# The scaled rows of x for the norms: from products with a diagonal matrix on TensorE to products on VectorE and transposes

## The chip, the cores and the metric

The kernel runs on one core of a Trainium2 chip. It is written in Bass: every engine (PE is TensorE, DVE is VectorE, ACT is ScalarE, POOL is GpSimd, SP is SyncE) has its own program, in the order in which the code issues it, and semaphores tie the programs together. The metric is the device time of one execution, in microseconds (us). Three executions of the kernel before took 1192.93, 1194.34 and 1195.01 us; the median is 1194.34.

## The reference

One step of a model with 2 layers that share router and group structure. There are 384 tokens of 1024 channels: 128 context tokens, modulated by `c_ctx`, and 256 latent tokens, modulated by `c`. Each layer normalizes x twice, once ahead of the mixer (window attention and a convolution module, merged by gates) and once ahead of a mixture of 16 experts:

```python
def rms_norm(x, g):
    xf = x.astype(jnp.float32)
    y = xf * lax.rsqrt(jnp.mean(xf * xf, axis=-1, keepdims=True) + EPS)
    return (y * g.astype(jnp.float32)).astype(x.dtype)

def modulate(x, g, shift, scale):
    return rms_norm(x, g) * (1 + scale) + shift

def trunk_layer(x, cond, attend, p, w_router, router_bias):
    mod = jax.nn.silu(cond) @ p['w_ada'] + p['b_ada']
    sh1, sc1, g1, sh2, sc2, g2 = jnp.split(mod, 6, axis=-1)
    mix, k, v = mixer(modulate(x, p['norm1'], sh1, sc1), p, attend)
    x = x + g1 * mix
    h = modulate(x, p['norm2'], sh2, sc2)
    x = x + g2 * moe(h, w_router, router_bias, p['w_e_gate'], p['w_e_up'], p['w_e_down'])
    return x, k, v
```

So the result of `modulate` is needed four times: twice in each of the two layers. A last `rms_norm` ends the step and isn't touched here.

## The kernel before

**Tiles.** The 384 tokens are `NT = 3` tiles of `P = 128`. `x` (`x_tok` in the trace) holds them in SBUF with tokens on the partitions, 3 tiles of 128 x 1024, in fp32. The products that follow want the normed rows with channels on the partitions: `hT` for the mixer, `h2T` for the experts, 8 blocks of 128 channels by 384 tokens. So each of the four stages scales a row by the reciprocal of its root, turns it, and applies the modulation, which by then is one scale and one shift per partition.

**A stage.** For each tile, ACT squares both halves of 512 channels with a running sum and takes the root (`square_half`, line 1366, result `rms`). DVE's `root_out` (line 1890) waits for it, takes the reciprocal `rstd`, a 128x1 instruction, and writes `diag`, the identity matrix times `rstd`, 128x128 (line 1896). PE's `turn_x(stage, which, i, l)` (line 795) takes half of a tile: `i` runs from 0 to 5, the tile is `i // 2`, the half `i % 2`. It waits for the bank of PSUM and for `diag_r` of the tile, and issues four matmuls of 128x128, in each of which 128 columns of x are the weights and `diag` streams: the result is that block of x, turned and scaled. Then `modulate` writes the tile to `hT` or `h2T` out of PSUM, with scale and shift: ACT's (line 1380) the four blocks of the first half, DVE's (line 1898, instruction in line 1905) the four of the second half.

**The four stages and the order around them.**

- First stage of layer 0 (about 12 to 45 us): x comes from memory. PE turns tiles 0 and 1 among the products that compute the modulation (line 780, weights `w_ada`). DVE does its three `root_out` and then waits for the parameters that PE turns (lines 768 and 769) before it makes coefficients and modulates. Tile 2 is turned behind the first qkv product (line 907) of tile 0.
- Second stage of each layer (about 289 to 320 us, and 865 to 896 us): the output products (lines 1079 to 1081) give PSUM tiles of 128x512, which DVE multiplies by the gate and adds to x (`add_mixed`, lines 2219 and 2222). PE's order is: output products of tiles 0 and 1 for the second half of the channels, `turn_x` 0 and 1, output products of tile 2, `turn_x` 2 and 3, router logits of tile 0 (line 1107), `turn_x` 4 and 5, logits of tiles 1 and 2, then 24 transposes of `h2T` back to rows (line 1132, `pe.transpose` with the identity). Behind these, layer 0 has products for the next layer's modulation and layer 1 has ten filling matmuls (`stay_busy`), and then the ranks of the routed tokens, which need the router's choice. DVE's order is `add_mixed` 0 to 3, `root_out` of tile 0, `add_mixed` 4, `root_out` of tile 1, `modulate` of tile 0, `add_mixed` 5, `root_out` of tile 2, `modulate` of tiles 1 and 2, and then the routing on the logits.
- First stage of layer 1 (about 600 to 620 us): DVE adds the last expert's rows to x, tile by tile, with `root_out` in between (lines 2400 to 2429), and modulates all tiles behind that. PE has nothing else to do then; it turns tiles 0 and 1, and tile 2 behind the first qkv product, as in layer 0.

**Matmuls and records.** A matmul of fp32 data is two records on PE in the trace (and two weight loads); a transpose of fp32 data is one. Lines 853 and 820 to 823 are the experts' products; line 1961, DVE, scales the first rows that experts give back, straight from PSUM. Line 2138 is a DVE product in the attention, from SBUF to SBUF.

**Memory.** `mix` is a large buffer in SBUF that holds, one after the other, the mixer's gates and attention rows (`gates`, `attnT`) and the squares (`squared`, its first 512 columns).

Of the kernel before, what the change touches and what calls it, by code (L numbers as in the profile page):

```python
# [24 lines left out]
ALU = mybir.AluOpType  # L25
# [3 lines left out]
P = 128  # L29
D = 1024  # L30
KD = D // P
DEPTH = 2
TC, TL = 128, 256
T = TC + TL
NT = T // P
# [140 lines left out]
def build(nc, A):  # L176
    START, USES, MOE_AT = bank_table()
    ctx = ExitStack()
    with ctx:
        start_of = {}  # L180

        def sb(name, shape, dt=F32):
            start_of[name] = (nc.sbuf_base + 31) // 32 * 32
            return ctx.enter_context(nc.sbuf_tensor(name, shape, dt))

        def sem(name):
            return ctx.enter_context(nc.semaphore(name))
# [3 lines left out]
        x = sb("x_tok", [P, NT, D])  # L191
# [15 lines left out]
        mix = sb("mix", [P, 2 * KD * T + 4 * T])  # L207
        gates = mix[:, 0:2 * KD * T].rearrange("p (m n) -> p m n", n=T)
        attnT = mix[:, 2 * KD * T:].rearrange("p (m n) -> p m n", n=T)
        squared = mix[:, 0:512]  # L210
        probs = sb("probs", [P, 2, 2, 3 * P])
        probsT = sb("probsT", [P, 2, 3, P])
        mixtmp = sb("mixtmp", [P, 2, T])
# [77 lines left out]
        ident = sb("ident", [P, P])  # L291
# [25 lines left out]
        ss = sb("ss", [P, NT * 10])  # L317
        st = sb("st", [P, 2, 8])

        diag = sb("diag", [P, NT, P])  # L320
        ssq = sb("ssq", [P, 2 * NT])
        half_ms = sb("half_ms", [P, NT])
        rms = sb("rms", [P, NT])
        rstd = sb("rstd", [P, NT])
# [31 lines left out]
        ps = ctx.enter_context(nc.psum_tensor("ps", [P, 8, 512], F32))  # L356
# [24 lines left out]
        half_ms_r = sem("half_ms_r")  # L381
        rms_r = sem("rms_r")
        rstd_r = sem("rstd_r")
        diag_r = sem("diag_r")
        out_half = sem("out_half")
        y_r = sem("y_r")
        y_scaled = sem("y_scaled")
# [357 lines left out]
        def _(pe):  # L745
# [49 lines left out]
            def turn_x(stage, which, i, l):  # L795

                b, n = use(stage, i, l)
                begin(b, n)
                t, h = i // 2, i % 2
                pe.wait_ge(diag_r, (2 * l + which) * NT + (t + 1))  # L800
                for k in range(4):
                    last = pe.matmul(ps[:, b, k * P:(k + 1) * P], x[:, t, (4 * h + k) * P:(4 * h + k + 1) * P], diag[:, t, :],
                                     start=True, stop=True)
                last.then_inc(full[b], 1)

            def expert_parts(n_of, fr, fs, slots, landed_s, land_at, half_s, own_s, own_at, xg_s, xg_at, gate_bank=2, rows=xgT):
# [75 lines left out]
            for l in range(DEPTH):  # L882
# [28 lines left out]
                if l == 0:  # L911
                    b, n = use("qkv", 0, l)
# [68 lines left out]
                for t in range(NT):  # L981
                    b, n = use("qT", t, l)
                    begin(b, n)
                    for p in range(4):
                        last = pe.transpose(ps[:, b, p * P:(p + 1) * P], qkv[:, t, p * P:(p + 1) * P], ident[:])
                    last.then_inc(full[b], 1)
                for i in range(2):
                    b, n = use("kT", i, l)
                    begin(b, n)
                    for j in range(4):  # L990
                        last = pe.transpose(ps[:, b, j * P:(j + 1) * P], kdup[:, 2 * i + j // 2, j % 2, :], ident[:])
# [43 lines left out]
                b, n = use("scores", 0, l)  # L1035
# [13 lines left out]
                for i, (s, v) in enumerate(((tapped, l * (CK * KC) + CK * KC), (csq_r, l + 1))):  # L1049
                    b, n = use("ln", i, l)  # L1050
                    begin(b, n)
                    pe.wait_ge(s, v)
                    for k in range(KC):
                        last = pe.matmul(ps[:, b, 0:CO], ones[:], (conv if i == 0 else csq)[:, k, :],
                                         start=(k == 0), stop=(k == KC - 1))
# [88 lines left out]
                b, n = use("rank", 0, l)  # L1144
# [4 lines left out]
                for t in range(NT):  # L1149
                    for i in range(t + 1):  # L1150
                        pe.matmul(ps[:, b, t * NE:(t + 1) * NE], before_b[:] if i == t else ones_b[:], chosen_b[:, i, :],
                                  start=(i == 0), stop=(i == t))
                for i in range(NT):
                    last = pe.matmul(ps[:, b, NT * NE:(NT + 1) * NE], ones_b[:], chosen_b[:, i, :], start=(i == 0), stop=(i == NT - 1))
# [23 lines left out]
                b, n = use("spread", 0, l)  # L1178
# [680 lines left out]
        def _(dve):  # L1859
# [30 lines left out]
            def root_out(q, t):  # L1890

                dve.wait_ge(rms_r, q * NT + (t + 1))
                dve.reciprocal(rstd[:, t:t + 1], rms[:, t:t + 1]).then_inc(rstd_r, 1)
                dve.wait_ge(rstd_r, q * NT + (t + 1))
                if q < 2 * DEPTH:
                    dve.tensor_scalar(diag[:, t, :], ident[:], rstd[:, t:t + 1], None, ALU.mult).then_inc(diag_r, 1)

            def modulate(stage, which, t, l):

# [74 lines left out]
            for l in range(DEPTH):  # L1974
# [187 lines left out]
                b, n = use("ln", 0, l)  # L2162
# [18 lines left out]
                b, n = use("ln", 1, l)  # L2181
# [252 lines left out]
            t = NT - 1  # L2434
# [43 lines left out]
```

## Time and profile before

| what | before |
|---|---|
| three executions, us | 1192.93, 1194.34, 1195.01 |
| profiled execution, us | 1193.36 |
| its span in the trace, us | 1191.6 |
| mean granted clock of PE in the span | 0.978 |
| PE busy, us | 1096.3 |
| DVE busy, us | 639.9 |
| ACT busy, us | 454.3 |

The profiled execution's own time is 1.8 us longer than the span, which runs from its first to its last recorded instruction. An engine's busy time is the union of its instructions, so a busy PE isn't PE at its peak. The granted clock is a share of TensorE's full clock of 2.4 GHz: 0.50 means 1.2 GHz, and a value between the two levels is a stretch with both. A busy time says nothing yet about the end: the chain of waits, which follows the last instruction back to what released it, does. In rows of the timeline the bracket at the end is the time that the engine stood idle before the row, and what ended it.

### The profile page before, as it was taken

To read this page: it belongs to the slowest core of one execution; us is meant where nothing else is said; L and a number is where in the kernel's file an instruction comes from. 1 tells how busy PE (TensorE), PEld (TensorE's weight loads), DVE (VectorE), ACT (ScalarE), POOL (GpSimd) and SP (SyncE) were. 2 spreads that over 40 slices of the span, in tenths; PEclk is the share of its full clock that TensorE was granted. 3 is DMA by queue.
4 is the path that set the end of the run, shared out by engine and by line. 5 is a ranking of instruction groups with operands and counts; after the bars stand their busy time and mean duration, and the time that the engine had idled before them with its cause. 6 is when DMAs were issued, how large, how long until landed. Compare 5 with 4: busy or idle time off the path is not lost.

```text
span 1191.6 us, 18071 instructions
## 1 busy us (share of the span) xinstructions
PE 1096.3 (92%) x6379; PEld 756.0 (63%) x6380; DVE 639.9 (54%) x1270; ACT 454.3 (38%) x815; POOL 70.9 (6%) x84
## 2 busy tenths in 40 slices
PE   3999889999998999899989988999999999999993
PEld 1799667768873444555469967775987554445551
DVE  0466899876550002554464779997647000245456
ACT  2434666454431122122254265765333221112224
POOL 2000000000100000100230000000001000000006
PEclk9999999999998999899999998999999999999996
DMA  7833655633598999999943364554117999999971
GB/s 305 293 111 126 246 211 203 219 109 109 206 409 340 391 382 418 416 420 421 389 151 107 124 224 170 212 213 177 38 60 295 355 410 424 419 418 419 422 326 54
DMA packets 84821, 319.94 MB, mean 268 GB/s; under 512 B 9409, under 2 KB 41569, under 8 KB 53452
## 3 DMA queue, kind: packets, MB, share of 16 engines
q1 hardware_dynamic: 77104, 302.25, 65.4%
q10 hardware_dynamic: 4428, 9.30, 2.1%
q0 software_dynamic: 3200, 7.26, 1.6%
q8 instruction: 49, 0.80, 0.3%
q14 instruction: 40, 0.33, 0.1%
HBM read 316.54 MB, written 8.95 MB: 273 GB/s over the span
## 4 chain that ended last, share of the span: by engine, by line
PE 59%; DVE 22%; DMA 10%; issue 6%; ACT 2%; DVEq 1%; POOL 0%; SPq 0%; POOLq 0%; ACTq 0%
PE ps L820 10%; PE ps L853 9%; DVE conv L2088 7%; PE ps L823 6%; PE ps L907 5%; PE ps L959 3%; PE ps L960 3%; PE ps L961 3%; PE ps L1173 3%; DMA back_rows<-expert_rows,row_at 3%; DMA ring<-in_w_in 2%; DMA ring<-in_w_e_up 2%; DMA ring<-in_w_ada 2%; DVE w_lo L2104 2%; PE ps L1081 2%
## 5 line engine op out<-in xcount | busy, mean ns | idle before, releaser
L1939 DVE TENSOR_TENSOR hid<-silu,ps 128x256 f32<-128x256 f32 (+1 forms) x32 | 14.8, 463 | 229.7 <-PE ps L820 117.9
L2088 DVE SCALAR_TENSOR_TENSOR conv<-ub,dw,conv 128x414 f32<-128x414 f32 x240 | 137.1, 644 | 0.1
L961 PE MATMUL ps<-h_hi,w_lo 128*128 128x384 f32 x384 | 130.1, 339 | 0.0
L820 PE MATMUL ps<-second,xgT 128*64 128x256 f32 x896 | 106.5, 386 | 4.1 <-issue 4.0
L820 PEld LDWEIGHTS ps<-second,xgT 128*64 128x64 f32 x896 | 65.8, 138 | 45.8 <-issue 20.8
L959 PE MATMUL ps<-h_hi,gate_hi 128*128 128x384 f32 x256 | 90.4, 353 | 0.3 <-DVE w_lo L2104 0.3
L1963 DVE SCALAR_TENSOR_TENSOR nat<-ps,weight,nat 128x512 f32<-128x512 f32 x96 | 66.2, 745 | 41.8 <-PE ps L879 41.8
L960 PE MATMUL ps<-h_lower,gate_hi 128*128 128x384 f32 x256 | 86.9, 339 | 0.0
L961 PEld LDWEIGHTS ps<-h_hi,w_lo 128*128 128x128 f32 x384 | 73.0, 190 | 0.0
L1405 ACT ACTIVATE hidT<-ps 128x256 f32<-128x256 f32 (+1 forms) x32 | 13.4, 417 | 153.4 <-PE ps L838 153.4
L853 PE MATMUL ps<-ring,hidT 128*64 128x512 f32 (+1 forms) x256 | 70.3, 610 | 1.2 <-issue 0.5
L820 PE MATMUL ps<-ring,xgT 128*64 128x256 f32 x576 | 66.3, 381 | 1.5 <-DMA ring<-in_w_e_gate 1.2
L853 PE MATMUL ps<-second,hidT 128*64 128x512 f32 (+1 forms) x256 | 65.2, 596 | 1.2 <-issue 1.1
L907 PE MATMUL ps<-ring,hT 128*128 128x256 f32 x288 | 62.9, 379 | 0.1
L780 PE MATMUL ps<-ring,condT 128*32 128x512 f32 x384 | 49.9, 634 | 12.4 <-DMA ring<-in_w_ada 12.4
L1947 DVE TENSOR_TENSOR orow_lo<-ps,orow_hi 64x512 fp32r<-64x512 f32 (+1 forms) x40 | 27.6, 689 | 60.2 <-ACT orow_hi L1425 55.1
L820 PEld LDWEIGHTS ps<-ring,xgT 128*64 128x64 f32 x576 | 43.3, 137 | 26.1 <-issue 8.6
L907 PEld LDWEIGHTS ps<-ring,hT 128*128 128x128 f32 x288 | 54.4, 190 | 7.8 <-issue 0.5
L959 PEld LDWEIGHTS ps<-h_hi,gate_hi 128*128 128x128 f32 x256 | 49.2, 192 | 6.1 <-issue 3.6
L853 PEld LDWEIGHTS ps<-ring,hidT 128*64 128x64 f32 (+1 forms) x256 | 24.8, 150 | 39.4 <-issue 37.9
L960 PEld LDWEIGHTS ps<-h_lower,gate_hi 128*128 128x128 f32 x256 | 49.3, 193 | 0.0
L1425 ACT ACTIVATE orow_hi<-ps 64x512 fp32r<-64x512 f32 (+1 forms) x40 | 23.7, 592 | 59.8 <-PE ps L853 59.3
(292 smaller groups left out, 2050.9 us busy)
## 6 DMA issues: line engine op xcount, KB each, us to landing
ring<-in_w_ada SPq DMA_DIRECT2D x48, 1024.0 KB, 7.9
second<-in_w_e_gate SPq DMA_DIRECT2D x32, 1024.0 KB, 11.4
second<-in_w_e_up SPq DMA_DIRECT2D x32, 1024.0 KB, 12.5
ring<-in_w_e_gate SPq DMA_DIRECT2D x32, 1024.0 KB, 15.6
second<-in_w_e_down SPq DMA_DIRECT2D x32, 1024.0 KB, 15.9
ring<-in_w_e_up SPq DMA_DIRECT2D x32, 1024.0 KB, 16.0
ring<-in_w_e_down SPq DMA_DIRECT2D x32, 1024.0 KB, 13.6
ring<-in_w_in SPq DMA_DIRECT2D x30, 1024.0 KB, 9.6
```

Source lines behind the costliest of these rows:

```text
L780: last = pe.matmul(ps[32 * j:32 * j + 32, b, :], condT[:, k, :], rows[:, j * 512:(j + 1) * 512], start=(k == 0), stop=(k == KD - 1))
L820: last = pe.matmul(ps[64 * hh:64 * hh + 64, b, 0:256], rows[:, k, 0:64], slots[at][:, o:o + 256], start=(k == 0), stop=(k == KD - 1))
L823: last = pe.matmul(ps[:, b, :], rows[:, k, :], slots[at][:, kk * 512:(kk + 1) * 512], start=(k == 0), stop=(k == KD - 1))
L853: last = pe.matmul(out, cols, slots[4 + part][:, o:o + 512], start=(k == 0), stop=(k == KE - 1))
L907: last = pe.matmul(ps[:, b, 0:256], hT[:, k, t * P:(t + 1) * P], ring[slot_of(l, "qkv", c, 0)][:, k * 256:(k + 1) * 256], start=(k == 0), ...
L959: pe.matmul(ps[:, b, 0:T], upper, hi[:, k, 0:T], start=(k == 0), stop=False)
L960: pe.matmul(ps[:, b, 0:T], upper, lower_rhs(k), start=False, stop=False)
L961: last = pe.matmul(ps[:, b, 0:T], lower[:, o:o + P], hi[:, k, 0:T], start=False, stop=(k == k_tiles - 1))
L1173: last = pe.matmul(ps[:, b, 0:HALF], part[:, t, k * P:(k + 1) * P], place[:, t, half_at * HALF:(half_at + 1) * HALF], start=(i == 0), stop ...
L1947: dve.tensor_tensor(orow_lo[a:z, o:o + 512], ps[a:z, 5 + h, :], orow_hi[a:z, o:o + 512].bitcast(F32), ALU.subtract).then_inc(fr[5 + h], 1)
L1963: dve.scalar_tensor_tensor(sums, ps[:, b, :], weight[:, t, bass.ds(at, 1)], sums, ALU.mult, ALU.add).then_inc(fr[b], 1)
L2088: dve.scalar_tensor_tensor(conv[:, i, :], src, w, conv[:, i, :], ALU.mult, ALU.add).then_inc(tapped, 1)
```

## The change

The product with the diagonal matrix is gone. `root_out` on DVE writes, in its place, the scaled rows themselves: two instructions of 128x512 per tile, `x` times `rstd`, to `normed_x`, a view of `mix` behind its first `512 + 8 * 384` columns. Each of the two raises the new semaphore `normed_r`, so PE's `turn_x` waits for its own half (`i + 1`) where it waited for the tile. `turn_x` transposes the four blocks of that half with `pe.transpose` and the identity. `diag` and its semaphore are removed. Waits, banks and everything behind PSUM stay as they are.

```diff
         squared = mix[:, 0:512]
+        normed_x = mix[:, 512 + KD * T:512 + KD * T + NT * D].rearrange("p (t d) -> p t d", d=D)
...
-        diag = sb("diag", [P, NT, P])
...
-        diag_r = sem("diag_r")
+        normed_r = sem("normed_r")
...
                 t, h = i // 2, i % 2
-                pe.wait_ge(diag_r, (2 * l + which) * NT + (t + 1))
+                pe.wait_ge(normed_r, (2 * l + which) * (2 * NT) + (i + 1))
                 for k in range(4):
-                    last = pe.matmul(ps[:, b, k * P:(k + 1) * P], x[:, t, (4 * h + k) * P:(4 * h + k + 1) * P], diag[:, t, :],
-                                     start=True, stop=True)
+                    last = pe.transpose(ps[:, b, k * P:(k + 1) * P], normed_x[:, t, (4 * h + k) * P:(4 * h + k + 1) * P], ident[:])
                 last.then_inc(full[b], 1)
...
                 if q < 2 * DEPTH:
-                    dve.tensor_scalar(diag[:, t, :], ident[:], rstd[:, t:t + 1], None, ALU.mult).then_inc(diag_r, 1)
+                    for h in range(2):
+                        row = slice(h * 512, (h + 1) * 512)
+                        dve.tensor_scalar(normed_x[:, t, row], x[:, t, row], rstd[:, t:t + 1], None, ALU.mult).then_inc(normed_r, 1)
```

No instruction changes its place among the others; what stands in the places is different. In DVE's program, at the end of the second stage of layer 0 (`mixed` is the gated output, `mix` in the changed kernel is `normed_x`), before:

```order
L1905 TENSOR_SCALAR h2T<-ps,coef,mod 128x128 x4
L2219 TENSOR_TENSOR mixed<-ps,g1b 128x512
L2222 TENSOR_TENSOR x_tok<-x_tok,mixed 128x512
L1893 RECIPROCAL rstd<-rms 128x1
L1896 TENSOR_SCALAR diag<-ident,rstd 128x128
L1905 TENSOR_SCALAR h2T<-ps,coef,mod 128x128 x8
```

and with the change:

```order
L1906 TENSOR_SCALAR h2T<-ps,coef,mod 128x128 x4
L2220 TENSOR_TENSOR mixed<-ps,g1b 128x512
L2223 TENSOR_TENSOR x_tok<-x_tok,mixed 128x512
L1892 RECIPROCAL rstd<-rms 128x1
L1897 TENSOR_SCALAR mix<-x_tok,rstd 128x512 x2
L1906 TENSOR_SCALAR h2T<-ps,coef,mod 128x128 x8
```

Two instructions of 128x512 stand between the reciprocal and the modulation, where one of 128x128 stood.

In PE's program, at the same place, behind the last output product (an order row is a matmul as the code issues it), before:

```order
L1081 MATMUL ps<-w_hi_63,merged_lo_75 128x512
L802 MATMUL ps<-diag,x_tok 128x128 x8
L1107 MATMUL ps<-ring5,h2T_50 128x16 x8
L802 MATMUL ps<-diag,x_tok 128x128 x8
L1107 MATMUL ps<-ring5,h2T_50 128x16 x16
L1132 MATMUL ps<-ident,h2T_50 128x128 x24
```

and with the change:

```order
L1080 MATMUL ps<-w_hi_63,merged_lo_75 128x512
L802 MATMUL ps<-ident,mix 128x128 x8
L1106 MATMUL ps<-ring5,h2T_50 128x16 x8
L802 MATMUL ps<-ident,mix 128x128 x8
L1106 MATMUL ps<-ring5,h2T_50 128x16 x16
L1131 MATMUL ps<-ident,h2T_50 128x128 x24
```

The order is the same; the eight matmuls of a tile are transposes of `normed_x` and no longer products of x with the diagonal.

## Rows read from the trace of the kernel before

**Rows 1.** The page: busy time by engine; the chain's shares.

```profile
PE 1096.3 (92%) x6379; PEld 756.0 (63%) x6380; DVE 639.9 (54%) x1270; ACT 454.3 (38%) x815; POOL 70.9 (6%) x84
PE 59%; DVE 22%; DMA 10%; issue 6%; ACT 2%; DVEq 1%; POOL 0%; SPq 0%; POOLq 0%; ACTq 0%
```

**Rows 2.** The chain by time (start, us, what); one row of the timeline.

```profile
43.02 1.78 PE ps L802 x16
304.30 1.78 PE ps L802 x16
562.43 26.99 DMA ring<-in_w_e_up
617.98 1.78 PE ps L802 x16
...
32.84 0.24 DVE L1969 COPY par<-ps 128x76 f32<-128x76 f32 x1 [9.78 <-PE ps L769]
```

**Rows 3.** Groups by form, TensorE: xcount | busy us, mean ns | idle.

```profile
L802 PE MATMUL ps<-diag,x_tok 128*128 128x128 f32 x192 | 25.3, 288 | 3.0 <-DVE diag L1896 3.0
L1132 PE MATMUL ps<-ident,h2T 128*128 128x128 f32 x48 | 7.3, 322 | 0.0
```

**Rows 4.** Groups by form, VectorE, columns as in rows 3.

```profile
L1896 DVE TENSOR_SCALAR diag<-ident,rstd 128x128 f32<-128x128 f32 x12 | 3.4, 286 | 0.4
L2138 DVE TENSOR_SCALAR probs<-probs,st 128x384 f32<-128x384 f32 x32 | 12.0, 417 | 0.6
L1961 DVE TENSOR_SCALAR nat<-ps,weight 128x512 f32<-128x512 f32 x12 | 8.3, 745 | 9.1 <-PE ps L879 9.1
```

**Rows 5.** Timeline, layer 0, second stage: start us, us, what [idle before].

```profile
314.31 0.29 DVE L1896 TENSOR_SCALAR diag<-ident,rstd 128x128 f32<-128x128 f32 x1
314.51 1.36 DVE L1905 TENSOR_SCALAR h2T<-ps,coef,mod 128x128 f32<-128x128 f32 x4
314.86 2.03 PE L802 MATMUL ps<-diag,x_tok 128*128 128x128 f32 x16
316.73 3.65 PE L1107 MATMUL ps<-ring,h2T 128*128 128x16 f32 x32
```

**Rows 6.** Timeline, layer 1, first normalizing, columns as in rows 5.

```profile
608.40 3.03 PE L802 MATMUL ps<-diag,x_tok 128*128 128x128 f32 x16 [2.74 <-DVE diag L1896]
612.27 0.16 DVE L1893 RECIPROCAL rstd<-rms 128x1 f32<-128x1 f32 x1 [0.72 <-ACT rms L1377]
612.47 0.29 DVE L1896 TENSOR_SCALAR diag<-ident,rstd 128x128 f32<-128x128 f32 x1
612.67 1.36 DVE L1905 TENSOR_SCALAR hT<-ps,coef,mod 128x128 f32<-128x128 f32 x4
614.28 3.69 PE L907 MATMUL ps<-ring,hT 128*128 128x256 f32 x16
```

**Rows 7.** Windows, layer 1: us, PE, PEld, DVE, ACT, POOL; clock, DMA, GB/s.

```profile
610.00:612.00 2.00, 1.74 (x8) 1.48 (x8) 1.47 (x4) 1.53 (x6) 0.00 (x0) 0.50 0.08 27
612.00:614.00 2.00, 2.00 (x16) 1.96 (x15) 1.70 (x6) 1.97 (x7) 0.00 (x0) 0.85 0.02 9
```

**Rows 8.** Windows, layer 1, end of the logits, columns as in rows 7.

```profile
894.00:896.00 2.00, 2.00 (x20) 2.00 (x20) 0.00 (x0) 0.63 (x3) 0.00 (x0) 0.98 1.01 426
896.00:898.00 2.00, 2.00 (x11) 2.00 (x10) 1.59 (x12) 1.13 (x3) 0.00 (x0) 0.50 1.01 426
898.00:900.00 2.00, 2.00 (x15) 2.00 (x14) 1.72 (x9) 1.49 (x4) 0.00 (x0) 0.67 1.01 422
```

**Rows 9.** Timeline, h2T's transposes, layer 0 and layer 1, columns as in rows 5.

```profile
320.22 2.82 PE L1132 MATMUL ps<-ident,h2T 128*128 128x128 f32 x24
...
895.77 4.48 PE L1132 MATMUL ps<-ident,h2T 128*128 128x128 f32 x24
```

**Rows 10.** Timeline, layer 0's second expert, columns as in rows 5.

```profile
364.97 6.31 PE L823 MATMUL ps<-ring,xgT_odd 128*128 128x512 f32 x8 [4.76 <-issue]
...
371.34 3.60 PE L823 MATMUL ps<-ring,xgT_odd 128*128 128x512 f32 x8
```

## The prediction

> **What bounds the kernel now.** I read the page first: TensorE (PE) is busy for 92% of the span and holds 59% of the chain of waits, VectorE (DVE) 22% [rows 1]. So time on PE counts wherever the chain runs through it. Next the chain in order of time: all four normalizing stages stand on it with PE pieces of line 802, 1.78 us for the 16 records of one tile [rows 2], so the products with the diagonal are on the path, not beside it. One transfer also stands on it, 26.99 us before the last expert of layer 0 [rows 2]; it starts when PE has given a slot back, so what moves PE ahead of it moves it too. I take a shift of a stage as a shift of the end.
>
> Then the groups by form. A product with the diagonal is two records per matmul: 192 for the 96 matmuls of four stages. The transposes of h2T (line 1132) are one record each, 48 for 48 [rows 3]. At full clock 24 of them take 2.82 us [rows 9], as close together as the 16 diagonal records in 2.03 [rows 5]. So a tile's 16 records become 8, and 1.78 us becomes 0.89.
>
> **The change part by part, at an unchanged clock.**
>
> DVE: the diagonal, 128x128, took 286 ns, and the next DVE instruction started 0.20 us after its start, 0.08 before its end [rows 4 to 6]. Now two products of 128x512 stand there. No row has a 128x512 product of a tensor by a per-partition scalar from SBUF to SBUF; nearest is 128x384 at 417 ns. From 286 (128 columns) to 417 (384) is 0.51 ns per column, so 128x512 is estimated at 0.48 us. The bounds are 0.42 (the 128x384 row) and 0.745 (128x512 read from PSUM) [rows 4]; I take 0.48, since the source lies in SBUF as in the 417 row. With the same overlap the second half starts 0.40 after the first and the next instruction 0.80 after: 0.60 more per tile than before. PE starts on the first half.
>
> First stage of layer 0 (chain at 43.02 us). Two of the three tiles are transposed before it, among the modulation's products; only the third is on the chain, between two groups of qkv products, its rows long ready. DVE's 0.60 per tile is hidden: it waits 9.78 us for PE behind its three tiles [rows 2]. Gain 0.89; without that cover the loss would be 1.8.
>
> Second stage of layer 0, and alike of layer 1. The first tile's products stand between dense output products (304.30 in [rows 2]), and x was ready long before: gain 0.89. From here everything starts 0.89 earlier. The third tile's diagonal at 314.31 [rows 5] becomes a pair at 313.42; DVE is free at 314.22 and does tile 1's upper half of h2T until 315.58, against 315.87 before. The logits of tiles 1 and 2 (line 1107, 316.73) waited for PE's 16 records; now they can start at about 315.7. PE does half of the transposing and waits for DVE instead, so of the second and third tile only 0.04 stays. Gain 0.93 in each layer. If the pair cost 0.745 per half, it would be 0.53 less.
>
> First stage of layer 1. Here DVE sets the pace: it adds the last expert's rows to x, tile by tile, with the diagonals between. Tile 0's pair pushes the last two tiles' sums, squares and roots by 0.60. Tile 1's falls into a wait of 0.72 for the root [rows 6] and costs nothing. Tile 2's pushes the upper half of hT (612.67) by another 0.60. So the first qkv product starts 1.20 later than 614.28 [rows 6], and the third tile's products behind it give 0.94 back (617.98 in [rows 2]): a loss of 0.26. With 0.745 per half, both pairs cost 0.5 more and tile 1's no longer fits its wait: 2.5 us worse with the two stages above.
>
> Sum at an unchanged clock: -0.89 - 0.93 - 0.93 + 0.26 = **-2.5 us**.
>
> **The clock.** PE's granted clock falls from full (2.4 GHz) to half (1.2) in places where PE has little to do, and two of the places are these stages. In layer 1's first stage PE stood idle for 2.74 us before the diagonal products at 608.40 [rows 6]; the clock was 0.50 from 610 to 612 and rose in the next two microseconds, with diagonal products still running [rows 7]. It cost nothing, since DVE set the pace. In layer 1's second stage the clock fell at the end of the 32 logits records (0.98, then 0.50), and rose while only the transposes of h2T ran [rows 8]; in layer 0 the same 32 records stayed at full clock, and the h2T transposes behind them took 2.82 us against 4.48 [rows 9]. So before, this block is on the edge: it falls in one of two layers, too late to slow the logits.
>
> The change takes half of PE's work out of exactly these blocks and puts waits in. After the last dense output product PE would have 0.9 us of transposes, 1.8 of logits, a wait of about 1, 0.9 of transposes, a wait of 0.8, and 3.65 of logits: 1.8 us of full products where 3.6 were. I expect the fall before the last 32 logits in both layers. Price: at half clock the h2T transposes come every 0.21 us against 0.11 (898 to 900 and [rows 9]); 32 records of 3.65 us [rows 5] become up to 6.9. Bounds: 0 (no fall, as layer 0 before) and 3.3; I take 3.3, since the fall should come at or before their start, and the products behind them would be slow for a while too.
>
> First stage of layer 1: PE now has 0.9 us of transposes at 608.6, nothing until 612.4, 1.7 us (at half clock), nothing until 615.4. Before, nearly unbroken products brought the clock back; now I expect it back only after qkv products have run. Bounds: 0, and half of the 6.31 us in which eight products of 128x512 ran at half clock after a gap of 4.76, against 3.60 for the next eight [rows 10], so 3.2. I take 2.0.
>
> The Trainium skill ("TensorE: Matmul & The Clock Gate", Part 4) says that transpose mode does not count as PE being busy for the full clock. The trace disagrees: the clock rose at about 899 with nothing but transposes on PE [rows 8, 9]. By the page the sum would be 1.7 us higher, as worked out among the rivals.
>
> Sum with the clock: -2.5 + 2.0 + 3.3 + 3.3 = **+6.1 us**. The profiled execution took 1193.36 us (span 1191.6), 0.98 below the median of 1194.34. Against the profile that gives 1199.5; I add it to the median: **1200.4**.
>
> **The rivals.**
>
> A, no fall beyond those of before: 1194.3 - 2.5 = 1191.8. For it: layer 0 stayed at full clock through 32 logits; the transposes are as dense as the products they replace. Against: layer 1 fell with twice the work. It decides on whether the half that is left on PE is enough to hold the clock.
>
> B, the logits fall in only one layer: -2.5 + 2.0 + 3.3 = +2.8, 1197.1. For it: before, one layer of two.
>
> C, the clock comes back later still. If transposes did nothing for it, the 24 of h2T in layer 0 would also run at half clock, and the routing behind them waits for PE: 4.48 - 2.82 = 1.7 more, 1202.1. In layer 1 they already ran so and cost nothing. Against: the rise at 899. This is what the Trainium skill's sentence above would give.
>
> D, the products on DVE run at 0.745 and no faster: 2.5 more, 1202.9. Against: both SBUF rows are well under it per column.
>
> **How the numbers follow.** Forecast 0.60, A 0.14, B 0.14, C 0.07, D 0.05. The forecast's own bounds run from about 1197 (half of each clock term) to 1202. The range leaves out A below and the far side of D above, 0.19 together: 1193.5 to 1203.5. About 0.2% (2.4 us) is what a measurement of this kernel can tell from no change, so the bounds of "same" are 1191.95 and 1196.7. A lies on the lower one: half of it is faster, 0.07. Same gets the other half, half of B and 0.03 of the forecast's lower end: 0.17. Slower 0.76.
>
> **What would show it.** Line 802: 96 records, 8 per tile. DVE's new products: 24, near 0.48 us. Granted clock: 0.50 somewhere between 312 and 320 and between 887 and 896, and still 0.50 after 615. Logits of the last two tiles: near 7 us, not 3.65. First qkv product of layer 1 about 1.2 us later against the last sum into x. If the logits take 3.65 in both layers and the clock stays full, the clock terms are wrong, and the time should be near 1192. If DVE's products are not near 0.48, the DVE terms are.

## The result and the profile after

The changed kernel took 1207.85 to 1210.34 us in four executions, median 1209.31; the kernel before, on the same chip, 1192.40 to 1195.01, median 1193.63. The ratio is 1.0133, with a 95% interval of 1.0119 to 1.0148: 15.7 us slower. The forecast was 1200.4, in a range of 1193.5 to 1203.5: the right sign, about 40% of the size, and the time lies outside the range.

From the page of the changed kernel (the span; busy time by engine; the granted clock of PE in 40 slices, in tenths; shares of the chain of waits):

```profile
span 1208.6 us, 17891 instructions
PE 1099.1 (91%) x6283; PEld 752.2 (62%) x6284; DVE 647.8 (54%) x1282; ACT 455.1 (38%) x815; POOL 70.2 (6%) x84
PEclk9899999999899999999989999999989999999996
PE 50%; DVE 22%; issue 14%; DMA 10%; ACT 2%; SPq 1%; DVEq 0%; POOL 0%; POOLq 0%; ACTq 0%
```

PE's busy time is not smaller but 2.8 us larger than in [rows 1], with 96 records fewer: what is left ran longer, since the mean granted clock is 0.967 where it was 0.978. In the chain, "issue" holds 14%, time for which the profile names no releaser; in [rows 1] it was 6%. The rows that the change is made of, by form (TensorE, then VectorE):

```profile
L802 PE MATMUL ps<-ident,mix 128*128 128x128 f32 x96 | 13.1, 280 | 6.1 <-DVE mix L1897 6.1
L1897 DVE TENSOR_SCALAR mix<-x_tok,rstd 128x512 f32<-128x512 f32 x24 | 10.6, 484 | 0.4
```

Line 802 has 96 records for 192 [rows 3], as forecast. The new product of 128x512 on DVE takes 484 ns, where 0.48 us was estimated from the rows of 128 and 384 columns [rows 4].

Where the two profiled executions drift apart, read at the same instruction of each (starts in us):

| place | before | after | late by |
|---|---|---|---|
| qkv products of layer 0 after the third tile (chain) | 44.81 | 47.54 | 2.7 |
| logits of the last two tiles, layer 0 | 316.73 | 318.73 | 2.0 |
| spread products of layer 0 (chain) | 332.81 | 339.14 | 6.3 |
| last expert of layer 0, its last product | 593.87 | 596.53 | 2.7 |
| qkv products of layer 1 after the third tile (chain) | 619.76 | 625.91 | 6.2 |
| logits of the last two tiles, layer 1 | 892.28 | 896.71 | 4.4 |
| spread products of layer 1 (chain) | 908.35 | 916.11 | 7.8 |
| last expert of layer 1, its last product (chain) | 1165.01 | 1180.86 | 15.9 |
| end of the span | 1191.6 | 1208.6 | 17.0 |

Half of the loss is there when layer 1's experts begin; the other half comes among them, far from any line that the change touches.

**The second stages.** PE in the changed kernel, layer 0 and then layer 1 (start us, us, what, idle before in brackets):

```profile
317.06 1.06 PE L802 MATMUL ps<-ident,mix 128*128 128x128 f32 x8 [0.84 <-DVE mix L1897]
318.73 6.12 PE L1106 MATMUL ps<-ring,h2T 128*128 128x16 f32 x32 [0.61 <-DVE h2T L1906]
324.69 5.36 PE L1131 MATMUL ps<-ident,h2T 128*128 128x128 f32 x24
...
895.03 1.06 PE L802 MATMUL ps<-ident,mix 128*128 128x128 f32 x8 [0.83 <-DVE mix L1897]
896.71 6.98 PE L1106 MATMUL ps<-ring,h2T 128*128 128x16 f32 x32 [0.61 <-DVE h2T L1906]
903.52 4.39 PE L1131 MATMUL ps<-ident,h2T 128*128 128x128 f32 x24
```

The two waits that the change brings are there, 0.84 and 0.61 us. The 32 logits took 6.12 and 6.98 us, for 3.65 in [rows 5]. In layer 0 the transposes of h2T behind them ran slow as well, 5.36 for 2.82 [rows 9]. So layer 0's stage lost 5.0 from the logits on (2.0 late at their start, and 7.0 at the products of line 780 behind h2T, 329.98 for 322.97), layer 1's 3.3.

**Layer 0's first stage.** The matmuls of line 756 are eleven filling ones before the first qkv product; below them, windows of the granted clock (us, PE busy, clock, DMA share, GB/s), all of the changed kernel:

```profile
38.26 4.85 PE L756 MATMUL ps<-ones_b 128*128 128x512 bf16 x11
...
36.00:38.00 2.00, 1.47 (x7) 0.59 1.10 349
38.00:40.00 2.00, 2.00 (x7) 0.50 1.10 347
40.00:42.00 2.00, 2.00 (x6) 0.50 1.11 350
42.00:44.00 2.00, 2.00 (x8) 0.70 1.10 347
```

and the same eleven in the kernel before:

```profile
37.02 2.53 PE L756 MATMUL ps<-ones_b 128*128 128x512 bf16 x11
```

At half clock they took 4.85 us for 2.53, and the stage ended 2.7 late where 0.9 of gain stood in the sum.

**Layer 1's first stage.** After:

```profile
612.24 1.06 PE L802 MATMUL ps<-ident,mix 128*128 128x128 f32 x8 [1.61 <-DVE mix L1897]
616.13 1.48 PE L802 MATMUL ps<-ident,mix 128*128 128x128 f32 x8 [2.82 <-DVE mix L1897]
619.25 5.78 PE L906 MATMUL ps<-ring,hT 128*128 128x256 f32 x16 [1.64 <-DVE hT L1906]
```

The first qkv products took 5.78 us for 3.69 [rows 6], 2.1 more. They started 4.97 later than before, 2.7 of which were there at the last expert. The rest is 2.3, where 1.2 was expected. A further fall, from 603 to 606 us, slowed the last expert's products ahead of the stage; a fall lies there in some kernels of either form, and nothing here shows that the change made it.

**Layer 1's experts.** First a row of the kernel before, with PE's longest wait among these experts that names no releaser; it stands in the middle of a group of 16 records of one line. Then the same wait in the changed kernel, with the seven records ahead of it, and one of DVE before it takes the third pair of gathered rows; last, the same two waits in a second profile of the changed kernel (`a_again`, below):

```profile
960.05 1.31 PE L820 MATMUL ps<-second,xgT 128*64 128x256 f32 x8 [2.07 <-issue]
```

```profile
962.33 1.07 PE L819 MATMUL ps<-second,xgT 128*64 128x256 f32 x7
968.20 2.29 PE L819 MATMUL ps<-second,xgT 128*64 128x256 f32 x9 [4.80 <-issue]
...
1098.15 2.61 DVE L2374 SCALAR_TENSOR_TENSOR nat<-back_rows,row_w,nat 128x1024 f32<-128x1024 f32 x2 [4.26 <-issue]
...
967.32 2.29 PE L819 MATMUL ps<-second,xgT 128*64 128x256 f32 x9 [5.08 <-issue]
...
1096.85 2.61 DVE L2374 SCALAR_TENSOR_TENSOR nat<-back_rows,row_w,nat 128x1024 f32<-128x1024 f32 x2 [4.19 <-issue]
```

All name "issue": no semaphore explains them. Behind PE's wait the clock falls too: it is 0.50 from 969 to 971 us. In the kernel before DVE waited 0.81 us at that place, for the rows themselves. The DMA queues in the two waits of the changed kernel (963.5 to 968 us, then 1094 to 1098; packets, MB, share of 16 engines):

```profile
q1 hardware_dynamic: 200, 1.42, 78.0%
q10 hardware_dynamic: 194, 0.34, 20.2%
q8 instruction: 1, 0.02, 1.3%
q14 instruction: 1, 0.01, 0.4%
```

```profile
q1 hardware_dynamic: 228, 1.65, 100.0%
q14 instruction: 1, 0.01, 0.5%
```

In each wait the queues are full, and transfers of the instruction queues lie among the weights: one on queue 8 (by the page 49 transfers, 0.80 MB, so 16 KB each) and one on queue 14 (40 and 0.33 MB, 8 KB each) in PE's wait, one on queue 14 in DVE's. PE's wait of 2.07 us in the kernel before has one on queue 8 as well. That suggests that the engines waited for their own code, and that the place of a wait hangs on where a block of code ends. The change took one record and one weight load out of PE's program for each of the 96 products replaced and put 13 instructions into DVE's ahead of layer 1's experts (one for each tile and stage, and one in a branch), so all code behind them moved.

### The profile page after: what moved, and what is told of

Its sections match the earlier page's. It is cut to its first block, busy times and chain, and to the rows that moved or that the text cites. A ratio compares the mean times of both kernels' runs of the same rounds, so it can differ in the third digit from the quotient of the medians.

```text
span 1208.6 us, 17891 instructions
## 1 busy us (share of the span) xinstructions
PE 1099.1 (91%) x6283; PEld 752.2 (62%) x6284; DVE 647.8 (54%) x1282; ACT 455.1 (38%) x815; POOL 70.2 (6%) x84
## 4 chain that ended last, share of the span: by engine, by line
PE 50%; DVE 22%; issue 14%; DMA 10%; ACT 2%; SPq 1%; DVEq 0%; POOL 0%; POOLq 0%; ACTq 0%
PE ps L819 7%; DVE conv L2089 7%; PE ps L852 6%; PE ps L906 5%; PE ps L958 3%; PE ps L822 3%; PE ps L959 3%; PE ps L960 3%; PE ps L1172 3%; DMA back_rows<-expert_rows,row_at 3%; DMA ring<-in_w_in 2%; DMA ring<-in_w_e_gate 2%; DMA ring<-in_w_ada 2%; DVE w_lo L2105 2%; PE ps L1078 2%
## 5 line engine op out<-in xcount | busy, mean ns | idle before, releaser
L1940 DVE TENSOR_TENSOR hid<-silu,ps 128x256 f32<-128x256 f32 (+1 forms) x32 | 14.8, 463 | 231.3 <-PE ps L819 120.4
L877 PE MATMUL ps<-orow_hi,ownT 64*128 64x512 f32 (+1 forms) x120 | 34.2, 480 | 14.8 <-DVE orow_lo L1948 12.1
```

Source lines behind the costliest of these rows:

```text
L877: pe.matmul(ps[:, b, :], ownT[a:z, t * P:(t + 1) * P], orow_hi[a:z, o:o + 512], start=True, stop=False)
```

## The experiments

Three causes had to be told apart: the clock, the longer work on DVE, and the place of the code; beside them, whether what is late at an expert stage is late at the end. Times are medians; each ratio is against the kernel before on the same chip.

### The work on PE put back: transposes twice, or products

`e1_twice`:

```diff
-                for k in range(4):
+                for k in (0, 1, 2, 3, 0, 1, 2, 3):
                     last = pe.transpose(ps[:, b, k * P:(k + 1) * P], normed_x[:, t, (4 * h + k) * P:(4 * h + k + 1) * P], ident[:])
```

> The changed kernel, with each transpose of normed_x issued twice: 192 records on line 802 again, as with the diagonal, and everything on VectorE as changed. Theory (the loss is the clock, since the change took half of PE's records out of these stages): the granted clock falls only where it fell before the change, logits of the last two tiles near 3.65 us in layer 0, and the time is that of before plus what the longer VectorE pairs cost at an unchanged clock, about 0.6 in each second stage and 1.2 in layer 1's first: 1196, between 1194 and 1199. Rival (the longer VectorE work itself is the loss): it stays near 1209. Rival (transposes do nothing for the clock): falls as in the changed kernel, 1209 or more.

`e2_products`:

```diff
-                    last = pe.transpose(ps[:, b, k * P:(k + 1) * P], normed_x[:, t, (4 * h + k) * P:(4 * h + k + 1) * P], ident[:])
+                    last = pe.matmul(ps[:, b, k * P:(k + 1) * P], normed_x[:, t, (4 * h + k) * P:(4 * h + k + 1) * P], ident[:],
+                                     start=True, stop=True)
```

> The changed kernel, with a product of normed_x and the identity in place of each transpose: PE's instructions are then those of the kernel before, with the identity in place of the diagonal, and VectorE works as in the changed kernel. This measures the VectorE part alone. Theory (clock): 1196, between 1194 and 1199, as with the transposes twice. Rival (VectorE's work is the loss): near 1209. Rival (transposes do nothing for the clock): 1196 here, while the transposes twice stay at 1209.

Measured: 1200.84 (ratio 1.0047, 1.0029 to 1.0065) and 1201.84 (1.0046, 1.0030 to 1.0063), the kernel before 1195.40. Both are some 8 us under the changed kernel's 1209.3, so a large part of the loss is on PE; but both put back the length of PE's code with its work, and both are over what the theory of the clock gave, so something else remained. In both profiles DVE's wait before the third gathered rows is still there, 4.19 and 4.33 us, while PE's is 1.78 and 2.68. As many records of transposes did as much for the time as the same number of records of products: by these times the Trainium skill's sentence that transpose mode does not count for the full clock ("TensorE: Matmul & The Clock Gate", Part 4) has no support here. The two profiles alone don't decide it. With transposes the 32 logits took 3.64 and 4.24 us in the two layers, with products 3.65 in both; but in the profile of e4_delay, which has products too, they took 4.45 and 4.15.

### The waits filled

`e3_fill`, the core of the edit:

```diff
+FILL = {("n1", 1, 0): 6, ("n1", 1, 2): 12, ("n2", 0, 4): 4, ("n2", 1, 4): 4}
...
                 begin(b, n)
                 t, h = i // 2, i % 2
+                if (stage, l, i) in FILL:
+                    stay_busy(b, FILL[stage, l, i])
...
+                    if t == 1:
+                        for _ in range(3):
+                            pe.matmul(ps[:, b, P:512], ones_b[:], ones_b[:].unsqueeze(1).to_broadcast([P, 3, P]), start=True, stop=True)
                     normed(pe, "n2", t, l)
```

and in the same way 6 ahead of the last modulation products of layer 0 and 7 ahead of layer 1's first qkv product.

> The changed kernel, with filling matmuls (128x512, bf16, 0.21 us each at full clock) where PE waited in its trace: 6 among the modulation products of layer 0; 4 before the third tile's transposes and 3 before the second tile's logits in each second stage; 6, 12 and 7 before the waits of layer 1's first stage. Theory (clock): the falls at 36, 319, 617 and 896 us are gone or shorter, and the time comes to what the sum gave at an unchanged clock, 1192, at most 1198 where one fall is left. Rival (the loss is in VectorE's work or in the late weight stream, whatever the clock): near 1209.

Measured: 1194.20, ratio 0.9987 (0.9974 to 1.0000). The time is that of the kernel before again. But the filling also moves PE's code, so this run alone can't say that it was the clock: in its trace PE waits nowhere among layer 1's experts as long as a microsecond without a releaser, and DVE's wait is still 4.42 us. The padded kernels below separate the two.

### A delay ahead of layer 1's experts

`e4_delay`:

```diff
-                    stay_busy(b, 10)
+                    stay_busy(b, 46)
```

> The kernel before, with 36 more filling matmuls ahead of the ranks in layer 1 (46 for 10): 36 x 0.213 = 7.7 us of delay at full clock, the lag that the changed kernel has at the spread products of layer 1 (916.11 against 908.35 us). Theory A (what is late at the last layer's experts is late once more there, in the weight stream and the gather of the rows): the end comes 14 to 17 us later, 1208 to 1211. Theory B (the delay passes through as it is, and the further 8 us of the changed kernel have another cause): 1202.

Measured: 1197.72, ratio 1.0015 (1.0003 to 1.0028): 2.3 us for 7.7. Both theories' times are missed. In its trace the spread products start 10.0 later (918.36 for 908.35), since the clock also fell in its second stages (logits of 4.45 and 4.15 us), and the third gather of rows, which is on the chain, 6.2 later (1079.98 for 1073.74). All that was made up was made up at one place: a group of 32 records of products is 9.9 late (960.74 for 950.86), and the next group of that size 6.1 (972.10 for 966.04). Between them lies PE's wait of 2.07 us of the kernel before, which is gone here, and with it the slow products behind that wait (3.60 us for 5.22). From there to the end the delay stays between 6.1 and 6.4. So the edit isn't a delay alone: its 36 matmuls also move PE's code, and what a pure delay costs stays open. But lateness doesn't grow among these experts, so the 8 us that the changed kernel lost there need a cause of their own.

### The place of the code

The block for overfull experts is never entered with these inputs. Instructions added to it in layer 0 don't run; they move the code of layer 1. `a_again` is the changed kernel as it is; the others are cut to their core (`a_pads` has both edits, 115 and 96, on the changed kernel; `p1_before_shift` the first with 13 on the kernel before):

```diff
                 def further():
+                    if l == 0:
+                        for _ in range(115):
+                            dve.memset(rstd[:, 0:1], 0.0)
                     last_rows(x_over)
...
                     settle(pe)
+                    if l == 0:
+                        stay_busy(0, 96)
                     with pe.Fori(0, OSTEPS) as i:
```

> The changed kernel again, on the chip of the other three of this group. Both theories: 1209, and in the trace the two stalls of layer 1's experts that no semaphore explains, PE about 4.8 us near 963 us and VectorE about 4.2 us near 1094 us.

> The changed kernel with instructions in the same never entered blocks: 96 filling matmuls in PE's program, which puts PE's code of layer 1's experts back where it lay before the change (96 transposes in place of 96 products of two records each), and 115 on VectorE, which with the 13 of the change makes 128. Nothing more runs. Theory (part of the loss is the place of the code): PE's stall near 963 us falls from 4.8 to about 2 us, VectorE's near 1094 us to about 1, and the time is 5 to 8 us shorter than that of the changed kernel, 1201 to 1204. Rival (the place of the code doesn't matter): as the changed kernel, 1209.

> The kernel before, with 13 instructions more in VectorE's program, in the block of layer 0 for overfull experts, which these inputs never enter: nothing more runs, but the code of layer 1 lies 13 instructions later, where the changed kernel has it. Theory (the late stall of VectorE before the third gathered rows is the load of its next piece of code, 8 KB, behind the weights on the full DMA queues, and where it falls depends on where the code lies): the stall of about 4.2 us appears near 1083 us, and the time is 3 to 5 us longer than that of before. Rival (the stall comes from the changed order of events): time and waits as before.

Measured: a_again 1209.27 (ratio 1.0120, 1.0083 to 1.0158), a_pads 1199.21 (1.0040, 1.0017 to 1.0063), p1_before_shift 1198.28 (1.0020, 1.0002 to 1.0038), the kernel before 1194.95. Code that never runs took 10.1 us off the changed kernel, where 5 to 8 were expected, and put 3.3 on the kernel before (2.4 by the ratio, whose interval begins just above 1). In a_pads the two waits, PE's and then DVE's:

```profile
963.04 0.59 PE L819 MATMUL ps<-second,xgT 128*64 128x256 f32 x2 [1.61 <-issue]
...
1086.33 2.61 DVE L2376 SCALAR_TENSOR_TENSOR nat<-back_rows,row_w,nat 128x1024 f32<-128x1024 f32 x2 [1.02 <-DMA back_rows<-expert_rows,row_at]
```

1.61 for 4.80, and 1.02, for the gathered rows, for 4.26. In p1_before_shift the place was forecast wrong. The chain shows a wait of 4.09 us, but at 1101.64, one expert later; DVE's wait for the rows is unchanged there. PE's wait is 3.25 us for 2.07, though this edit doesn't move PE's code:

```profile
963.67 1.08 PE L820 MATMUL ps<-second,xgT 128*64 128x256 f32 x8 [3.25 <-issue]
...
1101.64 4.09 issue
...
1087.82 2.61 DVE L2373 SCALAR_TENSOR_TENSOR nat<-back_rows,row_w,nat 128x1024 f32<-128x1024 f32 x2 [0.91 <-DMA back_rows<-expert_rows,row_at]
1107.22 1.41 DVE L1947 TENSOR_TENSOR orow_lo<-ps,orow_hi 64x512 fp32r<-64x512 f32 x2 [5.58 <-issue]
```

So moving the code by 13 instructions makes such a wait; counting instructions didn't say where.

Each engine's padding alone:

> The changed kernel with the 96 matmuls in PE's never entered block alone. Theory (each stall is the load of a piece of code of its own engine): PE's stall near 963 us is down to about 2 us, VectorE's of 4.2 us before the third gathered rows stays, and the time lies between: 1204, some 3 to 6 us under the changed kernel. Rival (one of the two paddings does it all, or both matter only together): 1199 or 1209.

> The changed kernel with the 115 instructions in VectorE's never entered block alone. Theory: VectorE's stall of 4.2 us is gone, PE's of about 4.8 us near 963 us stays, and the time lies between: 1204, some 3 to 6 us under the changed kernel. Rival as for the other half: 1199 or 1209.

Measured: 1204.88 (1.0087, 1.0070 to 1.0104) and 1203.55 (1.0075, 1.0058 to 1.0092), the kernel before 1194.63. In a_pe_pad, PE's wait and then DVE's:

```profile
963.18 0.59 PE L819 MATMUL ps<-second,xgT 128*64 128x256 f32 x2 [1.89 <-issue]
...
1089.17 2.60 DVE L2376 SCALAR_TENSOR_TENSOR nat<-back_rows,row_w,nat 128x1024 f32<-128x1024 f32 x2 [4.45 <-issue]
```

and in a_dve_pad:

```profile
964.65 2.29 PE L819 MATMUL ps<-second,xgT 128*64 128x256 f32 x9 [4.80 <-issue]
...
1091.45 2.60 DVE L2374 SCALAR_TENSOR_TENSOR nat<-back_rows,row_w,nat 128x1024 f32<-128x1024 f32 x2 [1.37 <-DMA back_rows<-expert_rows,row_at]
```

Each padding removes its own engine's wait and leaves the other's. The changed kernel's 1209.3 becomes 1204.9 or 1203.6 with one and 1199.2 with both: 4.4 and 5.7 alone, 10.1 together. Since the added instructions never run, this settles the cause as the place of each engine's own code.

The traces say the same without the stages ahead, in which the clock differs from one execution to the next. From the spread products of layer 1, at the start that the table above has (908.35 and 916.11), to the end of the span, the kernel before takes 283.3 us, the changed kernel 292.5 (292.4 in a_again), with PE's padding 288.9, with DVE's 286.7, with both 282.8: 3.5, 5.7 and 9.6 less.

That the engines wait for the code itself is inferred from the transfers. In each profile in which DVE waits over 4 us for no releaser before these rows (the changed kernel, a_again, a_pe_pad, e1_twice, e2_products, e3_fill) one transfer of queue 14 lies inside the wait, and one lies in that of p1_before_shift; in the waits of a_pads and a_dve_pad lies none.

The Trainium skill ("Runtime: NRT & Kernel Launch", "Instruction fetch mechanics") says that the engines' sequencers stream code in blocks by DMA while they run, that the cost is mostly hidden, and that a taken branch to code that isn't loaded stalls. The trace differs on the cost: of the 89 such transfers on the page of the profile, single ones stand in waits of 4.1 to 5.1 us with the queues full of weights, a third of a per cent of the time or more each. A taken branch isn't what PE's wait shows, since it stands between the seventh and the eighth record of one group of products, which the code issues without a branch.

### VectorE's pairs alone, and filling alone

`e2_pad` is e2_products with the 115 instructions on DVE: PE's work and, in layer 1's experts, the place of both codes as before the change. `b_fill` is the kernel before with filling (10 before the first transposing products of layer 1, 2 in layer 0, and a padding of 115 on PE):

> Products of normed_x with the identity on PE, as in e2_products, and the 115 instructions in VectorE's never entered block: PE's code and work are those of the kernel before, VectorE's code lies as before, and what is left of the change is the pair of products on VectorE. Theory: the time of before plus what the pairs cost at an unchanged clock, by my sum 0.6 in each second stage and 1.2 in layer 1's first stage, less 0.2 for the pairs being shorter: 1 to 3 us over before, 1196 to 1198. Rival (the 5.5 us of e2_products were the pairs): 1200 or more.

> The kernel before with filling matmuls where PE waits in it: 10 before the first transposing products of layer 1's first stage (2.74 us of waiting) and 2 among the modulation products of layer 0; 115 matmuls in PE's never entered block move the code behind it by 16 KB together with these. Theory (f_pads is faster than before because the change saves time once clock and code are as before): filling alone brings the kernel before nothing, 1194 to 1196. Rival (the filling is what makes f_pads faster): 1189 to 1192.

Measured: 1195.02 (1.0005, 0.9991 to 1.0018) and 1195.60 (1.0004, 0.9993 to 1.0015), the kernel before 1194.63. The pairs on DVE cost 0.4 us, which the noise covers; 5 of the 5.5 us of e2_products were the place of DVE's code. The same padding with transposes is a_pads (its padding on PE makes up for the shorter code): 1.0040 for 1.0005, so half the records on PE cost some 4 us, the gain and the clock together. Filling at these two places brings the kernel before nothing; filling its second stages wasn't tried.

### Clock and code both mended, and the filling by stage

`f_pads` is e3_fill with 115 instructions on DVE and 50 matmuls on PE in the never entered blocks; `f_again` is the same kernel once more, `f_first` and `f_second` have the filling of the first or of the second stages alone (64 and 82 matmuls on PE keep the code in place).

> The changed kernel with the filling matmuls of e3_fill and, in the never entered blocks, 50 matmuls on PE and 115 instructions on VectorE, which put the code of layer 1's experts back as in a_pads. Theory (clock and place of the code together are the whole loss): the sum at an unchanged clock, 2.5 us under the kernel before, 1191 to 1193. Rival (only the clock matters): as e3_fill, about 1 us under the kernel before.

> f_pads once more, beside the two halves on one chip. Theory: the two halves' gains add up, and it is again 4 to 7 us under the kernel before: 1188 to 1191. Rival (its 1189.7 was one chip's): 1193 or more.

> f_pads with the filling of the two first stages alone (64 matmuls in PE's never entered block, so that the code lies as in f_pads). From a_pads (1199.2) to f_pads (1189.7) the filling gave 9.5. Theory (each stage's fall costs what its own products run longer): layer 1's first qkv products cost about 2 us more at half clock and layer 0's filling matmuls about 2, so 1195 to 1197. Rival (the second stages are all of it): 1199.

> f_pads with the filling of the two second stages alone (82 matmuls in PE's never entered block). Theory: 32 logits records at half clock cost 2.5 to 3.4 us and the transposes of h2T behind them up to 2.5 in each layer, of which layer 0's part is hidden by the weight stream of its experts: 1192 to 1195. Rival (the first stages are all of it): 1199.

Measured: f_pads 1189.67 (ratio 0.9956, 0.9937 to 0.9975; the kernel before 1194.95), and in another group of runs f_again 1189.62 (0.9965, 0.9945 to 0.9986), f_first 1195.22 (1.0004, 0.9992 to 1.0015), f_second 1192.44 (0.9983, 0.9970 to 0.9996), the kernel before 1194.48. The version beats the kernel before by about 5 us and the changed kernel by about 20. PE in the second stages of f_again, and the slowest logits of f_pads:

```profile
315.35 3.72 PE L1119 MATMUL ps<-ring,h2T 128*128 128x16 f32 x32 [0.16 <-DVE h2T L1921]
318.92 4.36 PE L1144 MATMUL ps<-ident,h2T 128*128 128x128 f32 x24
...
888.98 3.72 PE L1119 MATMUL ps<-ring,h2T 128*128 128x16 f32 x32 [0.16 <-DVE h2T L1921]
892.55 4.49 PE L1144 MATMUL ps<-ident,h2T 128*128 128x128 f32 x24
...
889.71 4.65 PE L1119 MATMUL ps<-ring,h2T 128*128 128x16 f32 x32 [0.16 <-DVE h2T L1921]
```

The wait before the logits is 0.16 us for 0.61, and in f_again the logits take 3.72 us in both layers; the transposes behind them still run slow, as they did in layer 1 before the change [rows 9].

One profile doesn't show how often the clock falls; all of them together do. The same 32 logits, over both layers:

| transposing products ahead of them | logits of the last two tiles, us |
|---|---|
| 192 records (before, e1_twice, e2_products, e2_pad, b_fill, e4_delay, p1_before_shift) | 3.64 or 3.65 in nine, 4.15 to 4.46 in five |
| 96 records, the second stages not filled (after, a_again, a_pads, a_pe_pad, a_dve_pad, f_first) | 5.83 to 6.98 in all twelve |
| 96 records, the second stages filled (e3_fill, f_pads, f_again, f_second) | 3.72 in three, 4.60 to 4.82 in five |

So the kernel before falls here too in some executions, late; the change makes it fall early in all of these profiles, and the filling puts most of it back.

With the code of layer 1's experts in place, 1199.2 (a_pads) becomes 1195.2 with the first stages filled, 1192.4 with the second, 1189.6 with both: 4.0 and 6.8 alone, 9.6 together.

## Why the prediction failed, step by step

The step that failed is the sum itself: it put everything outside the four stages at nothing, and there, in layer 1's experts, the moved code cost 10.1 us.

**The sum at an unchanged clock** was -2.5 us. Its pieces hold where the trace shows them: 0.48 us for the new product, waits of 0.84 and 0.61 after the last output product (forecast: about 1 and 0.8), records halved. With the waits filled and the code of layer 1's experts put back, the change gives -4.9 (f_again) to -5.3 (f_pads) against the kernel before. That is 2.4 to 2.8 more gain than the sum had. Of this, 1.7 lies behind layer 1's spread products, from which both take 281.6 us to the end for 283.3 before: in place of PE's wait of 2.07 us at 960.05 they have one of 1.64 and 1.67 us some products later. Their code may lie a little better than that of the kernel before; no run tests it, and the rest isn't accounted for.

**The clock terms** were +8.6: 3.3 in each second stage and 2.0 in layer 1's first. The filling gave back 9.6: 6.8 with the second stages alone (forecast 6.6) and 4.0 with the two first stages alone. The mechanism was right, and the size of the terms near. Two details were not. In layer 0's second stage the clock came back later than forecast, after h2T's transposes, as in rival C; 5.0 us for 3.3. And the step "First stage of layer 0 ... Gain 0.89" left the clock out: PE works there only as the weights come, 18.22 us in the first 40 after the change, and the halved products were part of what it did. The clock fell at 36 us, and the stage lost 2.7. It isn't lost in every execution: in the profiles of a_pads, a_pe_pad and a_dve_pad, with the same instructions up to there, those eleven matmuls ran at full clock (2.54 us in a_pads). Of the ten profiles with the halved products four fell there (the changed kernel, a_again, f_second and, with filling, e3_fill), of the seven with 192 records none.

**"I take a shift of a stage as a shift of the end"** didn't hold in layer 0. Of the 6.3 us that layer 0 was late at its spread products, 2.7 were left at its last expert. The change moved PE's code there too: two waits of PE with no releaser in the kernel before, 4.76 us ahead of 364.97 [rows 10] and 1.94 ahead of 481.85, are 2.49 us and gone in the changed kernel. But e4_delay, whose code in layer 0 is that of the kernel before, also made up part: 2.8 us late at the spread products (335.58 for 332.81), 0.6 at the last expert (594.46 for 593.87). How much each did in the changed kernel isn't separated.

**The missing term** is the largest: 10.1 us for the place of the code. The prediction had no rival in which lines that the change doesn't touch become slower. The trace of before showed the sign: "issue" in 6% of the chain [rows 1], PE's wait of 2.07 us at 960.05 with no releaser, shown above, and the wait of 4.76 [rows 10], which the prediction used for the price of a slow clock without asking where the wait came from.

So the 14.3 us of the changed kernel (a_again) divide into -4.9 for the change with filling, +9.6 that the filling gave back and +10.1 that the padding gave back. The three are differences along one row of kernels, so that they add up (14.8, with two groups of the kernel before among them) is no further evidence. Without the 10.1 the changed kernel would stand where a_pads does, at 1199.2, close to the forecast. Part of that closeness is luck: in the profile layer 0's two stages lost 6.3 where the sum had 1.5, and 3.6 of it went again among layer 0's experts, which the sum didn't have either.

The rivals named were all about the clock or DVE's rate. A and B fall, since the logits of both layers ran at half clock; C holds in layer 0's second stage, though its reason isn't borne out (by the times of e1_twice and e2_products transposes did no less than products); D's price was not paid, since the product took 0.484 us and not 0.745.

## What to carry to other kernels

An edit that only makes an engine's work shorter can cost more than it saves where that work kept TensorE's clock up (some 4 us here): look at what else PE does in the stretch, and fill the waits that appear. An edit that changes the number of instructions moves all code behind it: where "issue" stands in the chain with the queues full, compare the change with padded twins before believing any cause. The same holds for control experiments: the 36 matmuls that were to be a delay alone moved the code as well, and took a wait away.

## What the runs showed of the hardware

- Waits of 4.1 to 5.1 us with no releaser, on PE and on VectorE, each with a transfer of an instruction queue inside, while the weights fill the DMA queues; 115 instructions that never run remove one, 13 make one.
- Halving PE's records in a block with short waits brought half clock to the 32 logits in twelve of twelve cases (5.83 to 6.98 us); with 192 records they took 4.46 at most.
- The clock isn't the same in every execution of the same instructions: layer 0's first stage fell to half clock in the profiles of the changed kernel and of a_again, and not in those of a_pads, a_pe_pad and a_dve_pad. The kernel before spread from 1191.40 to 1198.99 us over 31 executions on one chip, so a difference of 2 us needs many of them.
- By the times, records of transposes kept the clock as well as the same number of records of products: 1200.84 and 1201.84.
